# Borders between stages opened, setup reordered, five buffers of normed groups, and another order of chunks 1 and 2 in the sparse attention

## The chip, the cores and the metric

The kernel runs on the 8 cores of one Trainium2 chip, each core with one of the 8 sequences of the batch and with no exchange between them. The metric is the device time in microseconds of the slowest core. Cores 0 to 3 lie on one die, 4 to 7 on the other.

## The reference

One decoder block over 4096 tokens of width 1024, per sequence:

```python
u = rms_norm(h, attn_norm_g)
# u @ w_in is split into dq,dk,dv | nq and six key/value parts | nsa gates | merge gates
y_a = differential_attention(rope(dq), rope(dk), dv, lam)      # 4 heads x 2 scores, causal, 4096 keys
y_a = rms_norm(y_a, diff_subln_g) * (1 - lam_init) @ w_branch_a
o_c, o_s, o_w = nsa_attention(...)                             # compressed, selected (top 16 of 64 blocks), window 512
y_b = (g0*o_c + g1*o_s + g2*o_w) @ w_branch_b
h = h + (sigmoid(mg0)*y_a + sigmoid(mg1)*y_b) @ w_out
u = rms_norm(h, ffn_norm_g)
h = h + (silu(u @ w_gate) * (u @ w_up)) @ w_down               # d_ff 2816
return rms_norm(h, final_norm_g)
```

lam is exp(l0.l1) - exp(l2.l3) + 0.2, a number made from four rows of 64. The rope tables are sin and cos of position times 32 frequencies.

## The kernel before

Every engine runs a program written out by hand, and semaphores join them. There are 32 tiles of 128 tokens (t), in 8 groups of 512 (g, C). The stages, in the order of the five `*_prog` functions:

- **p0, `setup_stage`**: constants, weights of the first two heads, the angles of the rope tables on DVE (L176 to L200, once for sin and once for cos), lam on ACT, DVE and PE (L211, L202, L222, L206).
- **p2, `diff_stage`**: the differential attention. Its order is a table of slots (`diff_slots`). In slots 0 to 31 tile t is loaded (`diff_x_load`, ring of 4), squared on ACT (L545), its root taken on POOL (L365, L367), normed on DVE (L616), transposed on PE (L461), copied by ACT into `xg` (L527), projected for head 0 (L492), roped on DVE (L606 to L611), transposed again (L468) and copied (L564). `xg` holds three groups; each is stored to the scratch tensor `xTn_s` by SP when it is complete (L407) and its buffer is free when the store has landed (the wait in front of L527). From slot 35 a slot is one step of attention: two key tiles against 256 queries for both scores (L451), exp (L538), mask (L555), P times V (L512); 136 steps a head. The projections for head hd + 1 are spread over the steps of head hd, one tile in 4.25 slots, from groups that SP loads again from `xTn_s` (`load_group`, L397). What a chunk of 256 queries gives is combined, normed (L581 to L591), transposed (L476), copied (L560) and stored (L417).
- **p3a, `nsa_proj_stage`**: the projections of the sparse mixer for 32 tiles (L735), with rope on DVE (L626 to L633) and evacuation on ACT (L787 to L804).
- **p3b, `compress_stage`**: the compressed keys and values.
- **p3c, `nsa_att_stage`**: chunks C of 512 queries, three branches (CMP, WIN, SEL) and four head pairs j each: 96 chains of steps, in an order that `nsa_order` writes out. One step is QK (L1214 or L1221, masks L1229, L1234), exp (L1282), PV (L1253 or L1257). A chain collects in one of two pairs of PSUM banks (banks 4 and 5, or 6 and 7); DVE empties it (L1295 to L1315), POOL adds (L1176, L1167). `ybT` transposes a chunk's result through a pair of banks (L1274), `selT` the selection (L1266), `topk` is the selection on DVE, eight parts of four operations (the first is L1342), `qcopy` two copies of queries on POOL (L1143). For chunks 1 and 2 the order of two sequences of chains is mixed by `weave`.
- **p4, `tail_stage`**: per group of 512 tokens the gates (L1544: 8 matmuls of 512 columns) and the branch projections (L1548: 4), 16 of each, sigmoid on ACT (L1611), products on DVE (L1647, L1652), then w_out (L1564), residual (L1661) and norm; afterwards the feed forward part (L1579, L1593).

Between the stages p2, p3a, p3b, p3c and p4 stands `close`: all five engines meet before any goes on (L1781).

```python
def close(h, k):
    h.drain().then_inc(stage_done, 1)
    h.wait_ge(stage_done, 5 * k)
```

At the end of p3c, SP waits for the store of the last `ybT` before it comes to `close`; at the end of p2 for the last stores of `yaT_s`.

## Time and profile before

| what | us |
|---|---|
| median of the 2 runs | 3328.55 |
| the runs | 3528.39, 3128.7 |
| the profiled execution | 3123.07 |
| its span on the slowest core (6) | 3121.5 |
| spans of the cores | 3107.7 to 3121.5 |
| mean granted TensorE clock of the cores | 0.985 to 0.987 |
| PE busy | 2869.8 (92%) |
| ACT busy | 1681.9 (54%) |
| DVE busy | 1190.1 (38%) |

Two of the runs stand far apart: on this chip a program on all cores runs in some executions with one die at a lower clock, and 3528.39 is such a one; the profile belongs to the other kind. The stages in the span of core 6: setup to 38.5 us, norm and first head's projection to about 135, differential attention to 799.8, sparse projections 802.6 to 963, compression to 986, sparse attention to 1714.5, tail from 1717.9 to the end. How to read the rows of a timeline: start in us, duration, engine, line, operation and operands, and in square brackets how long the engine had been idle before it and what ended that. SPq is the queue that issues SP's DMAs. Granted clock 1.00 is 2.4 GHz, 0.50 is 1.2 GHz; a figure between is a stretch that has both.

### The profile page before, as it was taken

To read this page: it belongs to the slowest core of one execution; us is meant where nothing else is said; L and a number is where in the kernel's file an instruction comes from. 1 tells how busy PE (TensorE), PEld (TensorE's weight loads), DVE (VectorE), ACT (ScalarE), POOL (GpSimd) and SP (SyncE) were. 2 spreads that over 40 slices of the span, in tenths; PEclk is the share of its full clock that TensorE was granted. 3 is DMA by queue.
4 is the path that set the end of the run, shared out by engine and by line. 5 is a ranking of instruction groups with operands and counts; after the bars stand their busy time and mean duration, and the time that the engine had idled before them with its cause. 6 is when DMAs were issued, how large, how long until landed. Compare 5 with 4: busy or idle time off the path is not lost.

```text
span 3121.5 us, 65021 instructions; the slowest of 8 cores (3107.7 to 3121.5 us)
## 1 busy us (share of the span) xinstructions
PE 2869.8 (92%) x24245; PEld 1598.1 (51%) x24510; DVE 1190.1 (38%) x3098; ACT 1681.9 (54%) x2410; POOL 385.9 (12%) x533
## 2 busy tenths in 40 slices
PE   3799999999898888888887999999799999999998
PEld 2466565656556556555555444444344444444444
DVE  6754646452684433331200444444122222222222
ACT  5788787889445899999998233333111111111111
POOL 3321212110101332222110000000000000000000
PEclk9899999999999999999999999999899999999999
DMA  7874544201923200000010833434543543542531
GB/s 195 232 107 87 97 75 89 61 10 36 89 65 61 46 14 14 14 14 9 2 62 8 182 128 117 154 108 155 169 143 121 180 144 110 189 147 102 196 133 57
DMA packets 165774, 305.94 MB, mean 98 GB/s; under 512 B 84961, under 2 KB 104802, under 8 KB 157154
## 3 DMA queue, kind: packets, MB, share of 16 engines
q1 hardware_dynamic: 74450, 262.60, 24.6%
q0 software_dynamic: 91024, 39.16, 12.5%
q8 instruction: 210, 3.44, 0.5%
q14 instruction: 90, 0.74, 0.1%
HBM read 282.17 MB, written 70.25 MB: 113 GB/s over the span
## 4 chain that ended last, share of the span: by engine, by line
PE 65%; ACT 20%; DVE 7%; issue 4%; DMA 3%; SPq 0%; DVEq 0%; POOLq 0%; POOL 0%; ACTq 0%
PE banks L1579 18%; ACT arena L1282 16%; PE banks L1593 10%; PE banks L1544 7%; PE banks L512 7%; PE banks L492 4%; PE banks L451 4%; PE banks L1548 4%; PE banks L1564 3%; PE banks L1221 3%; ACT arena L538 2%; DMA arena<-wgu_s 2%; DMA arena<-x 1%; PE banks L1257 1%; DVE arena L629 1%
## 5 line engine op out<-in xcount | busy, mean ns | idle before, releaser
L1282 ACT ACTIVATE arena<-banks 128x1024 bf16<-128x1024 f32 (+1 forms) x744 | 685.3, 1017 | 34.6 <-PE banks L1234 13.5
L1579 PE MATMUL banks<-arena 128*128 128x512 bf16 x2759 | 608.6, 380 | 23.6 <-DMA arena<-wgu_s 20.6
L538 ACT ACTIVATE arena<-banks 128x1024 bf16<-128x1024 f32 (+1 forms) x544 | 523.1, 1015 | 102.3 <-PE banks L451 99.8
L1579 PEld LDWEIGHTS banks<-arena 128*128 128x128 bf16 x2816 | 275.4, 98 | 354.0 <-issue 24.1
L1221 PE MATMUL banks<-arena 128*128 128x512 bf16 (+7 forms) x1525 | 346.4, 341 | 79.0 <-ACT arena L1282 47.3
L1623 ACT ACTIVATE arena<-banks 128x512 f32<-128x512 f32 x176 | 104.7, 596 | 487.8 <-PE banks L1579 487.8
L512 PE MATMUL banks<-arena 128*128 128x129 bf16 x4224 | 325.0, 221 | 9.5 <-DVE arena L583 9.3
L512 PEld LDWEIGHTS banks<-arena 128*128 128x128 bf16 x4224 | 265.9, 98 | 83.3 <-issue 48.4
L1593 PE MATMUL banks<-arena 128*128 128x512 bf16 x1380 | 303.7, 379 | 1.5
L1257 PEld LDWEIGHTS banks<-arena 128*128 128x128 bf16 x5424 | 247.0, 97 | 112.6 <-issue 13.8
L1671 DVE TENSOR_TENSOR arena<-arena,banks 128x512 bf16<-128x512 f32 x176 | 121.0, 688 | 480.0 <-PE banks L1579 477.9
L1257 PE MATMUL banks<-arena 128*128 128x65 bf16 x5424 | 279.6, 193 | 0.9 <-issue 0.3
L1544 PE MATMUL banks<-arena 128*128 128x512 bf16 x993 | 239.5, 381 | 6.5 <-SPq L1781 5.0
L492 PE MATMUL banks<-arena 128*128 128x384 bf16 x1024 | 225.6, 334 | 0.4
L1593 PEld LDWEIGHTS banks<-arena 128*128 128x128 bf16 x1408 | 137.8, 98 | 166.1
L451 PE MATMUL banks<-arena 64*128 64x256 bf16 (+1 forms) x2176 | 211.9, 273 | 8.2 <-ACT arena L538 7.5
L1632 ACT ACTIVATE arena<-arena 128x1024 bf16<-128x1024 f32 x32 | 33.8, 1057 | 291.7 <-DVE arena L1686 291.7
L1611 ACT ACTIVATE arena<-banks 128x512 f32<-128x512 f32 x128 | 76.2, 596 | 198.9 <-PE banks L1544 197.0
L1647 DVE TENSOR_TENSOR arena<-arena,banks 128x512 f32<-128x512 f32 x128 | 87.9, 688 | 197.7 <-PE banks L1548 182.4
L1544 PEld LDWEIGHTS banks<-arena 128*128 128x128 bf16 x1024 | 99.3, 98 | 119.7 <-issue 6.5
L1221 PEld LDWEIGHTS banks<-arena 128*128 128x128 bf16 (+1 forms) x1632 | 92.2, 95 | 116.3 <-issue 105.5
L1300 DVE RECIPROCAL arena<-banks 128x8 f32<-128x8 f32 x64 | 13.3, 208 | 354.4 <-PE banks L1257 353.9
(174 smaller groups left out, 3003.0 us busy)
## 6 DMA issues: line engine op xcount, KB each, us to landing
arena<-wgu_s SPq DMA_DIRECT2D x176, 512.0 KB, 4.1
arena<-xTn_s SPq DMA_DIRECT2D x40, 1024.0 KB, 5.8
arena<-x SPq DMA_DIRECT2D x64, 512.0 KB, 4.8
h_s<-arena SPq DMA_DIRECT2D x32, 512.0 KB, 5.2
arena<-h_s SPq DMA_DIRECT2D x32, 512.0 KB, 7.5
y<-arena SPq DMA_DIRECT2D x32, 512.0 KB, 2.7
xTn_s<-arena SPq DMA_DIRECT2D x8, 1024.0 KB, 8.1
hT_s<-arena SPq DMA_DIRECT2D x8, 1024.0 KB, 3.9
```

The source lines that it names most:

```text
L451: ins = h.matmul(bk(b0 + st)[:, kk * 256:kk * 256 + w], kT[64 * st:64 * st + 64, 1, kt * 128:(kt + 1) * 128], kT[64 * st:64 * st + 64, 0, ...
L492: ins = h.matmul(bk(PJ[T])[:, 0:384], xg[n % 3][:, k, (t % 4) * 128:(t % 4 + 1) * 128], W[hd % 2][:, k, :], start=k == 0, stop=k == 7, ski ...
L512: ins = h.matmul(bk(4 + st)[:, qs * 129:qs * 129 + 129], P[i % 5][:, st, off:off + 128], dv[hd % 2][:, 2 * p + kk, 0:129], start=p == 0 an ...
L538: h.activation(out=P[i % 5][:, :, 0:w], in_=bk2(i % 2)[:, :, 0:w], func=AF.Exp, scale=0.125)._wait_ge(qk_pe, 2 * (i + 1)).then_inc(ex_a, 1)
L1221: ins = h.matmul(to, K, Q, start=i == 0, stop=mask is None, skip_group_check=True)
L1257: ins = h.matmul(bk(o + g)[:, qs * 65:qs * 65 + 65], lhsT, V[:, kt, g, 0:65], start=not begun, stop=st["last"], skip_group_check=True)
L1282: h.activation(out=P[k % 4][0:m, :, 0:hi], in_=bk2(k % 2)[0:m, :, 0:hi], func=AF.Exp, scale=0.125)._wait_ge(qk_pe, 2 * (k + 1)).then_inc(e ...
L1544: ins = h.matmul(bk(b0), c.Wmg[:, k, i * 1024 + dc * 128:i * 1024 + (dc + 1) * 128], xg[gb][:, k, :], start=k == 0, stop=k == 7, skip_grou ...
L1548: ins = h.matmul(bk(b0 + 1), Wx[:, k, dc * 128:(dc + 1) * 128], yg[gb][:, k, :], start=k == 0, stop=k == 3, skip_group_check=True)
L1579: ins = h.matmul(bk(b0 + i), wr[J % 6][:, i, k, :], hT[G % 2][:, k, :], start=k == 0, stop=k == 7, skip_group_check=True)
L1593: ins = h.matmul(bk(6 + n2), actT[:, j, qs * 128:(qs + 1) * 128], c.Wd[:, j, n2 * 512:(n2 + 1) * 512], start=j == 0, stop=j == 21, skip_gr ...
L1671: h.tensor_tensor(out=actT[:, j, :], in0=sgl[J % 3], in1=bk(2 * (J % 3) + 1), op=ALU.mult).then_inc(act_v, 1)
```

## The change

- **Setup.** Positions and frequencies are loaded first under a semaphore of their own, then x tile 0, the norm weights, x tile 1, then what lam needs. The angles wait for the first two only. The cos angle is made from the reduced sin angle (three operations where there were ten; the first table takes nine). lam comes after the angles; its exp on ACT comes after the tables; its difference (DVE), spreading (PE) and copy (DVE) stand in slots 6, 8 and 12 of p2. The weights of head 1 are loaded at slot 26, and the identity and two norm weights of the later stages at slot 76.
- **Five buffers.** The two buffers `c.nxg` of the next stage join `xg`. Groups 0 to 2 are stored at once, groups 3 to 7 in slots 42, 48, 54, 60 and 66. Head 1 projects groups 3 to 7 from the buffers where they still lie, and then 0, 1, 2, which are loaded; heads 2 and 3 go from 0 to 7 in three buffers. `ready` is the number of projected tiles that a chunk of queries has to wait for in this order.
- **Borders.** p0's PE and ACT parts are gone, and the barriers between p2 and p3a and between p3c and p4. Where an engine would overwrite something, it waits for that alone: `wait_diff_stored` (DVE and POOL, at the start of p3a), `wait_diff_read_out` (PE, second bank of tile 1), `last_transposes` (PE, ahead of the third gate of p4), `wait_last_read_out`, `wait_results_added`, `wait_results_stored`. Two barriers stay.
- **Chunks 1 and 2.** `weave` gives way to an order written out; `qcopy` of chunk 2 goes from slot 58 to slot 22 of p3c; `topk` of every chunk stands one slot closer to its last CMP chain.

```diff
     def sync(h):
-        for t in range(2):
-            diff_x_load(c, h, t)
-        h.dma_start(out=pos_i, in_=c.pos_d).then_inc(const_ld, 16)
-        h.dma_start(out=invf_b, in_=c.invf_d.partition_broadcast(128)).then_inc(const_ld, 16)
+        h.dma_start(out=pos_i, in_=c.pos_d).then_inc(pos_ld, 16)
+        h.dma_start(out=invf_b, in_=c.invf_d.partition_broadcast(128)).then_inc(pos_ld, 16)
+        diff_x_load(c, h, 0)
+        h.dma_start(out=c.gattn_b, in_=c.attn_g_d.partition_broadcast(128)).then_inc(c.gattn_ld, 16)
+        diff_x_load(c, h, 1)
         h.dma_start(out=lam_sb, in_=c.lam_d).then_inc(const_ld, 16)
-        h.dma_start(out=c.gattn_b, in_=c.attn_g_d.partition_broadcast(128)).then_inc(const_ld, 16)
         h.dma_start(out=c.g08[:], in_=c.subg_d.partition_broadcast(128)).then_inc(const_ld, 16)
         for t in range(2, c.DXR):
             diff_x_load(c, h, t)
-        h.dma_start(out=c.ident_f[:], in_=c.ident_d).then_inc(late_ld, 16)
-        h.dma_start(out=c.gffn_b[:], in_=c.ffn_g_d.partition_broadcast(128)).then_inc(late_ld, 16)
-        h.dma_start(out=c.gfin_b[:], in_=c.fin_g_d.partition_broadcast(128)).then_inc(late_ld, 16)
-        h.wait_ge(const_ld, 80)
-        h.wait_ge(late_ld, 48)
+
+    def late_loads(h):
+
+        h.dma_start(out=c.ident_f[:], in_=c.ident_d).then_inc(c.late_ld, 16)
+        h.dma_start(out=c.gffn_b[:], in_=c.ffn_g_d.partition_broadcast(128)).then_inc(c.late_ld, 16)
+        h.dma_start(out=c.gfin_b[:], in_=c.fin_g_d.partition_broadcast(128)).then_inc(c.late_ld, 16)
+
+    c.late_loads = late_loads
...
-        diff_w_load(c, h, 1)
 
     def vector(h):
         h.memset(c.eps_t[:], EPS)
         h.memset(c.mhalf[:], -0.5).then_inc(c.half_v, 1)
         h.memset(ones_row, 1.0)
-        h.wait_ge(const_ld, 80)
+        h.wait_ge(pos_ld, 32)
...
+        h.wait_ge(const_ld, 32)
...
+    def tables(h):
+        for i, dst in enumerate((c.sin_t, c.cos_t)):
+            h.wait_ge(ang_v, i + 1)
+            h.activation(out=dst, in_=tmpa[i], func=AF.Sin).then_inc(c.tab_a, 1)
+        h.wait_ge(lam_v, 1)
+        h.activation(out=lam_s[:, 2:4], in_=lam_s[:, 0:2], func=AF.Exp).then_inc(lam_a, 1)
...
-    xg = [cv.t(BF16, 8, 512) for _ in range(3)]
+    xg = [cv.t(BF16, 8, 512) for _ in range(3)] + c.nxg
...
+    def wait_diff_stored(h):
+
+        h.wait_ge(ya_st[0], 16 * 2 * NCQ)
+        h.wait_ge(ya_st[1], 16 * 2 * NCQ)
+
+    def wait_diff_read_out(h):
+
+        h.wait_ge(ov_v, 3 * 4 * NCQ)
+
+    c.wait_diff_stored, c.wait_diff_read_out = wait_diff_stored, wait_diff_read_out
+
+
+    group = list(range(NG)) + [3, 4, 5, 6, 7, 0, 1, 2] + 2 * list(range(NG))
+    buf = [n % 5 for n in range(NG)] + [3, 4] + [(n + 2) % 3 for n in range(NG + 2, 4 * NG)]
+    LD0 = NG + 5
+    tile = [4 * group[T // 4] + T % 4 for T in range(4 * NT)]
+
+    def ready(hd, cq):
+
+        return max(T for T in range(hd * NT, hd * NT + NT) if tile[T] < 2 * cq + 2) + 1
...
+            if k == NT - 6:
+                diff_w_load(c, h, 1)
...
-            h.wait_ge(xTn_st[n % 3], 16 * stored(n))
-            h.dma_start(out=xg[n % 3], in_=c.xTn_s[n % NG]).then_inc(xg_ld[n % 3], 16)
+            h.wait_ge(xTn_st[group[n]], 16)
+            if n - 3 < LD0:
+                h.wait_ge(xTn_st[group[n - 3]], 16)
+            h.dma_start(out=xg[buf[n]], in_=c.xTn_s[group[n]]).then_inc(xg_ld[buf[n]], 16)
+
+        def store_group(n):
+            h.wait_ge(xtc_a, 4 * (n + 1))
+            h.dma_start(out=c.xTn_s[n], in_=xg[buf[n]]).then_inc(xTn_st[n], 16)
 
         for k, s in enumerate(slots):
+            if k >= NT + 8 and k % 6 == 0 and (k - NT - 8) // 6 < 5:
+
+                store_group(NG - 5 + (k - NT - 8) // 6)
+            if k == NT + 44:
+                c.late_loads(h)
             if "hn" in s and s["hn"] + DXR < NT:
                 h.wait_ge(nhn_v, s["hn"] + 1)
                 diff_x_load(c, h, s["hn"] + DXR)
             if "pj" in s and s["pj"][2] == 8 and s["pj"][0] % 4 == 3:
                 n = s["pj"][0] // 4
-                if n < NG:
-                    h.wait_ge(xtc_a, 4 * (n + 1))
-                    h.dma_start(out=c.xTn_s[n], in_=xg[n % 3]).then_inc(xTn_st[n % 3], 16)
+                if n < NG - 5:
+                    store_group(n)
             if "pj" in s and s["pj"][2] == 8 and s["pj"][0] % 4 == 3:
 
                 n = s["pj"][0] // 4 + 3
-                if NG <= n < 4 * NG:
+                if LD0 <= n < 4 * NG:
...
-                    h.wait_ge(qkc_v, hd * NT + 2 * cq + 2)
+                    h.wait_ge(qkc_v, ready(hd, cq))
...
-                if t % 4 == 0 and g >= 3:
-                    h.wait_ge(pj_pe, 4 * (g - 2))
-                    h.wait_ge(xTn_st[g % 3], 16 * (g // 3))
-                h.copy(out=xg[g % 3][:, :, (t % 4) * 128:(t % 4 + 1) * 128], in_=bkb(2 + t % 2).rearrange("p (a b) -> p a b", a=8)).then_inc(xtc_a, 1)
+                if t % 4 == 0 and g >= 5:
+                    h.wait_ge(pj_pe, 4 * (g - 4))
+                    h.wait_ge(xTn_st[g - 5], 16)
...
+                    if t == 1 and bi == 1:
+                        c.wait_diff_read_out(h)
...
     def vector(h):
+        c.wait_diff_stored(h)
         h.memset(c.vs_aug[:, :, :, 64:65], 1.0)
...
-    com, win = four(2, CMP), four(2, WIN)
-    weave(four(1, SEL), com[:2] + [transposes("ybT", 0)] + com[2:] + win[:3] + [transposes("selT", 2)] + win[3:])
+    com, win, sel = four(2, CMP), four(2, WIN), four(1, SEL)
+    for f, _ in enumerate(items(sel[0], 0), 1):
+        if f == 2:
+            alone(transposes("ybT", 0), 1)
+        if f == 4:
+            alone(com[0], 1)
+    nest(win[0], 1, com[1], 3)
+    nest(sel[1], 0, com[2], 3)
+    nest(win[1], 1, com[3], 3)
+    alone(sel[2], 0)
+    alone(win[2], 1)
+    nest(sel[3], 0, transposes("selT", 2), 4)
+    alone(win[3], 1)
...
-            slots[end[(C, CMP, 3)] + 6 + (3 if C > 3 else 2) * m]["topk"] = (C, m)
-        slots[phase[C - 1] + 6]["qcopy"] = C
+            slots[end[(C, CMP, 3)] + 5 + (3 if C > 3 else 2) * m]["topk"] = (C, m)
+        slots[phase[C - 1 if C > 2 else 0] + 6]["qcopy"] = C
...
+    yb_bf = cv.t(BF16, 4, 512)
+    ybT_st = cv.t(BF16, 4, 512)
...
+                    if q == 2:
+                        c.last_transposes(h)
...
+                if n == 0:
+                    c.wait_results_added(h)
...
         def tensor_prog(h):
-            p0.tensor(h)
             p2.tensor(h)
+            p3a.tensor(h)
             close(h, 1)
-            p3a.tensor(h)
+            p3b.tensor(h)
             close(h, 2)
-            p3b.tensor(h)
-            close(h, 3)
             p3c.tensor(h)
-            close(h, 4)
             p4.tensor(h)
...
```

The five engines' programs change alike. How the rows of DVE, SP and PE move at three places:

DVE, before: from the start of the program to the first normed tile. L169 waits for all five constants; L616 is the norm.

```order
L169 TENSOR_SCALAR g<-g 128x128
L170 SCALAR_TENSOR_TENSOR arena<-arena 1x64
L172 CAST arena<-arena 128x32
L174 SCALAR_TENSOR_TENSOR arena<-arena 1x64
L176 TENSOR_TENSOR arena<-arena 128x1024
...
L200 TENSOR_SCALAR arena<-arena 128x1024
L182 TENSOR_SCALAR arena<-arena 128x1024
...
L202 TENSOR_TENSOR arena<-arena 1x1
L204 TENSOR_SCALAR arena<-arena 1x1
L206 COPY neglam<-banks 128x1
L549 MEMSET arena 128x32 x2
L616 SCALAR_TENSOR_TENSOR arena<-arena 128x1024 x5
```

DVE, after: L173 waits for positions and frequencies, L205 for lam's rows, L666 is the norm.

```order
L173 CAST arena<-arena 128x32
L175 TENSOR_TENSOR arena<-arena 128x1024
...
L197 TENSOR_SCALAR arena<-arena 128x1024
L199 TENSOR_SCALAR arena<-arena 128x1024
L201 TENSOR_TENSOR arena<-arena 128x1024
L203 TENSOR_SCALAR arena<-arena 128x1024
L205 TENSOR_SCALAR g<-g 128x128
L206 SCALAR_TENSOR_TENSOR arena<-arena 1x64
L209 SCALAR_TENSOR_TENSOR arena<-arena 1x64
L593 MEMSET arena 128x32 x2
L666 SCALAR_TENSOR_TENSOR arena<-arena 128x1024 x5
L221 TENSOR_TENSOR arena<-arena 1x1
```

What moved: twenty operations of 128x1024 stood between L176 and L202, ten for each table; now nine and three stand ahead of the first norm, and lam's two small operations behind the fifth.

SP, before: the DMAs of slots 0 to 40 from the first store of a group on. L289 loads a tile of x, L407 stores a group, L397 loads one back.

```order
L407 DMA xTn_s<-arena 128x4096
L289 DMA arena<-x 128x1024 x4
L407 DMA xTn_s<-arena 128x4096
L397 DMA arena<-xTn_s 128x4096
L289 DMA arena<-x 128x1024
L407 DMA xTn_s<-arena 128x4096
L397 DMA arena<-xTn_s 128x4096
L407 DMA xTn_s<-arena 128x4096
L397 DMA arena<-xTn_s 128x4096
L417 DMA yaT_s<-arena 128x256
```

SP, after: the same from the third store on (L302 loads a tile of x, L435 stores a group, L459 stores a result, L431 loads a group back).

```order
L435 DMA xTn_s<-arena 128x4096
L302 DMA arena<-x 128x1024 x13
L435 DMA xTn_s<-arena 128x4096 x3
L459 DMA yaT_s<-arena 128x256 x2
L435 DMA xTn_s<-arena 128x4096
L459 DMA yaT_s<-arena 128x256
L435 DMA xTn_s<-arena 128x4096
L459 DMA yaT_s<-arena 128x256 x3
L157 DMA ident_f<-ident 128x128
L158 DMA gffn_b<-ffn_norm_g 128x1024
L159 DMA gfin_b<-final_norm_g 128x1024
```

What moved: the last 13 tiles of x have no store and no load of a group between them; in the order before, the load of a group (L397), which waits for a store to land, stood ahead of the last tile of x.

PE, before: slots 61 to 66 of p3c, around the transposes of chunk 0's result (banks2 is the first pair of result banks, banks3 the second; 128x128 x8 is PV of a CMP chain, each its own chain).

```order
L1253 MATMUL banks3<-arena 128x128 x8
L1221 MATMUL banks1<-arena 128x512 x2
L1257 MATMUL banks2<-arena 128x65 x4
L1274 MATMUL banks3<-ident_bf,arena 128x128 x16
L1221 MATMUL banks0<-arena 128x512 x2
L1253 MATMUL banks3<-arena 128x128 x8
L1214 MATMUL banks1<-arena 128x512 x2
L1229 MATMUL banks1<-arena,ident_bf 128x512 x2
```

PE, after: slots 55 to 59, around the same transposes (L1244).

```order
L1331 MATMUL banks2<-arena 128x65 x8
L1288 MATMUL banks0<-arena 128x512 x2
L1303 MATMUL banks0<-arena,ident_bf 128x512 x2
L1331 MATMUL banks2<-arena 128x65 x8
L1244 MATMUL banks3<-ident_bf,arena 128x128 x16
L1295 MATMUL banks1<-arena 128x512 x2
L1308 MATMUL banks1<-arena,ident_bf 128x512 x2
L1331 MATMUL banks2<-arena 128x65 x8
L1295 MATMUL banks0<-arena 128x384
```

What moved: before, a CMP chain ended in banks3 in the slot ahead of the transposes and the next began there behind them, with one step between; now steps of a SEL chain in banks2 stand on both sides, and the four CMP chains of chunk 2 lie 4 to 8 slots apart.

## Rows read from the trace of the kernel before

**Rows 1.** The page, part 4: shares of the chain that ended last.

```profile
PE 65%; ACT 20%; DVE 7%; issue 4%; DMA 3%; SPq 0%; DVEq 0%; POOLq 0%; POOL 0%; ACTq 0%
```

**Rows 2.** Timeline of the setup, 0 to 40 us.

```profile
1.06 0.87 SPq L289 DMA_DIRECT2D arena<-x  x2
...
15.12 0.23 DVE L169 TENSOR_SCALAR g<-g 128x128 f32<-128x128 f32 x1 [13.75 <-DMA g<-diff_subln_g]
...
17.08 0.69 DVE L182 TENSOR_SCALAR arena<-arena 128x1024 f32<-128x1024 f32 x1
...
20.16 1.23 DVE L190 TENSOR_TENSOR arena<-arena 128x1024 f32<-128x1024 f32 x1
...
26.37 1.28 ACT L216 ACT_TABLE_LOAD   x1 [5.40 <-DVE arena L200]
...
37.16 1.28 DVE L616 SCALAR_TENSOR_TENSOR arena<-arena 128x1024 bf16<-128x1024 f32 x1
```

**Rows 3.** DMA issues (count, KB each, median us to landing): 1.0-1.5, 5.6-7.4, 5.4-6.0 us.

```profile
arena<-x SPq DMA_DIRECT2D x1, 512.0 KB, 4.3
...
arena<-x SPq DMA_DIRECT2D x1, 512.0 KB, 13.6
...
arena<-w_in POOLq DMA_DIRECT2D x1, 256.0 KB, 21.6
```

**Rows 4.** Timeline of PE in slots 0 to 33, 38 to 130 us.

```profile
67.58 0.61 PE L461 MATMUL banks<-ident_bf,arena 128*128 128x128 bf16 x8 [2.60 <-DVE arena L616]
...
85.72 0.61 PE L461 MATMUL banks<-ident_bf,arena 128*128 128x128 bf16 x8 [0.57 <-DVE arena L616]
...
88.98 0.61 PE L461 MATMUL banks<-ident_bf,arena 128*128 128x128 bf16 x8 [1.20 <-DVE arena L616]
...
128.91 1.01 PE L461 MATMUL banks<-ident_bf,arena 128*128 128x128 bf16 x8 [7.51 <-DVE arena L616]
```

**Rows 5.** Waits of SP's queue, 38 to 145 us: us in total, times, longest.

```profile
SPq L396 <- DMA xTn_s<-arena: 16.2, 2, 8.6
```

**Rows 6.** Timeline of the border between p2 and p3a.

```profile
799.21 0.27 PE L476 MATMUL banks<-ident_bf,arena 128*128 128x128 bf16 x2 [4.57 <-DVE arena L591]
...
802.24 0.11 DVE L753 MEMSET arena<- 128x64 bf16 x1 [2.43 <-SPq L1781]
...
802.62 10.57 PE L735 MATMUL banks<-arena 128*128 128x512 bf16 x47 [3.13 <-SPq L1781]
...
805.92 0.42 DVE L626 TENSOR_TENSOR arena<-banks,arena 128x256 f32<-128x256 f32 x1 [3.28 <-PE banks L735]
```

**Rows 7.** Timelines of ACT and PE in p3c, around slots 60 to 66.

```profile
1058.42 1.02 ACT L1282 ACTIVATE arena<-banks 128x1024 bf16<-128x1024 f32 x1 [2.14 <-PE banks L1221]
1063.06 1.02 ACT L1282 ACTIVATE arena<-banks 128x1024 bf16<-128x1024 f32 x1 [3.62 <-PE banks L1229]
...
1060.51 1.01 PE L1253 MATMUL banks<-arena 128*128 128x128 bf16 x8 [2.16 <-DVE arena L1332]
```

**Rows 8.** Timeline of the border between p3c and p4, and of p4's first group.

```profile
1706.53 1.48 PE L1257 MATMUL banks<-arena 128*128 128x65 bf16 x28
...
1711.10 1.86 PE L1274 MATMUL banks<-ident_bf,arena 128*128 128x128 bf16 x16 [3.09 <-POOL arena L1176]
...
1717.93 3.19 PE L1544 MATMUL banks<-arena 128*128 128x512 bf16 x7 [4.96 <-SPq L1781]
...
1724.43 1.89 PE L1544 MATMUL banks<-arena 128*128 128x512 bf16 x8
...
1776.80 1.29 DVE L1661 TENSOR_TENSOR arena<-banks,arena 128x512 f32<-128x512 f32 x2 [3.14 <-DMA arena<-x]
```

**Rows 9.** DMA issues of the border, 1700 to 1760 us.

```profile
arena<-w_down POOLq DMA_DIRECT2D x2, 2816.0 KB, 44.9
```

**Rows 10.** Busy us of each engine, TensorE clock, DMA share, GB/s, in two stretches.

```profile
1060.00:1100.00 40.00, 35.74 (x513) 23.20 (x516) 19.77 (x67) 35.38 (x39) 13.89 (x11) 0.93 0.09 22
...
1730.00:1750.00 20.00, 19.89 (x92) 9.07 (x93) 8.23 (x12) 4.39 (x8) 0.00 (x0) 1.00 1.07 166
```

216 lines of the change are left out of this document (106 added, 110 removed).

## The prediction

> **What bounds the kernel now.** I read the page first, its chain of waits above all. PE holds 65% of the chain that ended last, ACT a fifth [rows 1]. ACT's share is the exponentials of the two attentions. The change touches neither: it removes no matmul and no exponential, and takes eight operations of DVE away. So what it can win is time in which nobody on the chain works. I then looked for such time in the timelines, at each place that the diff touches: the setup, the 32 tiles of the first head's projection, the border after the differential attention, chunks 1 and 2 of the sparse attention, the border ahead of the tail. In each group the reader should look at the bracket behind a row, the idle time ahead of it, and at what ended it. Last I took the clock of two stretches.
>
> **Setup.** Before, DVE stands until 15.12, when all five constants are there, does both tables and lam's small work, and norms tile 0 at 37.16 [rows 2]. That norm is the head of everything that follows. Three parts go.
> - The wait. Positions and frequencies are now the first DMAs of SP. The trace has no landing for them alone. The first load of the queue, 32 times as large, landed 4.3 us after its issue at 1.06 [rows 2, 3]: 5.4. The other end is that they land no sooner than the five did, at 15.1. I take 5.4, since they stand ahead of every large load of their queue: 9.7 us less. At the far end it is 0.
> - The operations. 20 operations of 1024 columns become 12. Gone are six of the short kind (0.69, with the gap to the next 0.77) and two of the long kind (1.23, with the gap 1.30) [rows 2]: 4.6 + 2.6 = 7.2 us.
> - lam. Twenty operations from 17.08 on, 14 at 0.77 and 6 at 1.30, end at 35.7; the norm starts at 37.16, so lam's way over ACT, DVE, PE and back costs 1.5 us. It goes. Its operations on DVE come back in slots 6 and 12 beside the norms, where DVE has no room: I put them at 0.8, about what four small operations and two drains take of those 1.5.
>
> Norm weights, lam's rows and the x tiles must be there by 18.6. With ten large loads queued at once the last of x took 13.6 us [rows 3]; head 1's weights and the two late norm weights are no longer among them, so I hide them all. Setup: 9.7 + 7.2 + 1.5 - 0.8 = **17.6 us less**, between 7.9 and 19.
>
> **First head's projection.** Its pace is about 2.6 us a tile: the starts at 85.72 and 88.98 are 3.26 apart, with 0.63 more idle in the second than the 0.57 of a tile without trouble [rows 4]. DVE sets that pace (each tile's transpose waits for its norm, L616) and nothing in the change makes DVE faster. What goes are the waits above it. The largest is 7.51 at 128.91, 6.9 more than 0.57 [rows 4]: SP stood for the landing of a store (16.2 us in two waits, 8.6 the longer [rows 5]) to load a group, with the last tile of x behind it. In the order after, no store and no load of a group stands among the last 13 tiles. Four rows are like 88.98 (idle 1.20, 1.24, 1.58, 0.78; 2.5 more than 0.57 together), while 1 MB stores ran beside the loads of x; groups 3 to 7 are no longer stored there, so they go. The 2.60 at 67.58 [rows 4] stays: groups 0 to 2 are stored as before. The clock falls in the long wait, the transposes after it take 1.01 and not 0.61; with the projections behind them I count 0.5. So 6.9 + 2.5 + 0.5 = 9.9 less.
>
> Against it stands what is new on POOL at slot 26, the three DMAs of head 1's weights, which took 21.6 us to land at the start [rows 3], now beside the last x tiles. Tile t + 4 is issued when t is normed and needed three tiles on, 7.8 us. If it takes 13.6, as the last x did among the weights [rows 3], the pace breaks by 5.8 once; if as long as alone, 4.3, by nothing. I take 1.5, nearer to nothing, because those 13.6 us had four x tiles and the norm weights in the same queue. Result **8.4 us less**, between 4.1 and 10.
>
> The Trainium skill (DMA: Bandwidth & Descriptors, Queues, rings and completion order) states that each DMA engine takes turns between the queue rows that have work, a packet at a time. By that rule x does not stand behind the weights, the 1.5 falls away and the kernel ends at 3079; the row with 13.6 does not separate the two queues and so neither bears it out nor speaks against it.
>
> The five late stores run in slots 42 to 66, under attention steps that wait for ACT and PE; five groups of head 1 are not loaded at all, so that queue has less to do. Cost nothing; if the cover fails, PE waits for a group at tile 52 and it shows as L536 behind a load. `ready` gives slot 186 for the fifth chunk of head 1, whose last tile is due at 183: nothing, at worst one slot, 0.9.
>
> **Border to the sparse projections.** PE does the last transposes at 799.21, which wait for DVE's norm, and starts to project at 802.62 behind the barrier [rows 6]. Without it, it starts at 799.6. DVE sets the pace of that stage; its first rope waits for PE, at 805.92, and moves as much. DVE has to wait for the store of the last result itself, and its row at 802.24 bounds that landing [rows 6]; PE's first eight matmuls end at about 802.7, after it. **3.0 less**, and no less than 2.5.
>
> **Chunks 1 and 2.** ACT waits 2.14 and 3.62 us at 1058 and 1063, since PE waited at 1060.51 for DVE to empty the banks of the transposes, between two CMP chains in the same banks [rows 7]. The new order has SEL steps on both sides. 5.8 go. New are `topk` 11 slots later, with two slots between its last part and `selT`, and POOL's two copies at slot 22 between its additions; I put 0.8 for them. **5.0 less**; at worst the new order waits as the old did (0), at best 6.5.
>
> **Border to the tail.** The last PV ends at 1708.0, the gates begin at 1717.93, and the third gate at 1724.43 [rows 8]. Now two gates come straight after the PV. A matmul at full clock takes 19.89 / 92 = 0.216 [rows 10], twelve of them 2.6; so 5.2, then 16 transposes, 1.1 warm where they took 1.86 [rows 8], and the third gate at 1714.4: 10.0 less. The transposes need POOL's last addition, which was through at 1711.0 (they started at 1711.10, behind it), and now stand at 1713.3: no wait. What is late next is x for tile 3: DVE waited 3.14 for it at 1776.80 [rows 8] beside w_down, which takes 44.9 us to land in the median of its two halves [rows 9] and still starts after the last store. With p4 10 us earlier it is met again, and the gates of group 1 stand behind DVE. I put 1.5 (nothing to 5). **8.5 less**, between 5 and 10.
>
> **Sum.** 17.6 + 8.4 + 3.0 + 5.0 + 8.5 = 42.5. The profiled execution took 3123.07, so **3080.6 us**. Of the two runs shown the one at 3128.7 is of the same kind, 0.2% above the profiled one; the other and with it the median (3328.55) are not, and I compare with neither.
>
> **Rivals.**
> - *The start stays full* (0.20). Positions, or the norm weights behind them, land late because weights, mask and x fill the DMA engines. For it: the constants took until 15.12, small as some are. Against: they stood behind x, here they lead. Setup then gives 7.9 and not 17.6: 3090.
> - *x stays late* (0.12). The stalls of the first 32 tiles were of x itself, not of the stores, and head 1's weights make new ones. For it: 67.58, only one store in. Against: 128.91 is a wait of SP for a store by name. That part then gives 1 us: 3088.
> - *The stall moves in p3c* (0.05): `selT` waits for the later `topk`, PE stands about 5 us, and what was won there is lost twice: 3091.
> - *The clock* (0.04), on the other side. PE works on with fewer pauses, and the chip might grant it less. Chain time on PE is 65% of 3121.5 [rows 1], 2029 us. The gain is gone when the mean clock falls from 0.985 by 2.1%, to 0.965. If the 0.93 of 1060 to 1100 held throughout [rows 10], it would cost 2029 x (0.985 / 0.93 - 1) = 120 us: 3200. Against: 1730 to 1750 has PE busy without a pause at 1.00 [rows 10], and 0.93 stands right after two waits.
>
> **How the numbers follow.** My case has 0.59. Its own range is 3070 to 3090: setup and the tail can each miss by 3 to 5, and two executions of one kind lie up to 0.2% apart (3123.07 and 3128.7), 6 us. The best ends of the five parts (19 + 10 + 3 + 6.5 + 10) give 3075, the first three rivals 3088 to 3091. With 9 us for scatter and for what I have not seen below and 11 above, the range is 3066 to 3102. What a measurement of this kernel can tell from no change is about 2%, 62 us: below 3061 or above 3185. The first takes a gain that I have not seen, since the best ends add up to 3075: 0.05; the clock gives the second: 0.04; 0.91 within.
>
> **What would show it.** First norm of DVE at 18 to 19 us; PE's 32 transposes at 2.6 us each with one gap of about 2, the last before 105; the first projection of p3a (L788 of the kernel after) straight behind the last transposes of p2; no ACT wait over 1.5 us in slots 52 to 70 of p3c; PE without a pause over 1 us at the start of the gates. Wrong I am if the first norm comes after 25 us, if x waits add up to over 8 us there, or if the mean clock is below 0.975.

## The result, and the profile after

The kernel after takes 3097.5 us in the median of 11 runs (lowest 3094.32), the kernel before 3129.46 in the median of 10 beside it; the ratio is 0.9901, with a 95% interval of 0.9889 to 0.9913. By the ratio that is 31 us less. The interval stays clear of 1, but the step is below the 2% from which a kernel counts as faster, so it counts as the same. Forecast were 3080.6 us, 42.5 less, in a range of 3066 to 3102. The direction was right and 3097.5 lies in the range, but 16.9 us above the forecast. Some 12 of them are in the sum. The rest is in its base: 3123.07, the one execution profiled, is lower than every one of the ten runs beside the result, which begin at 3125.0. The question is where the 12 went. Some executions of most kernels here, and of the kernel before beside them, ran with one die at a lower clock; ratios leave them out, and where they pull a median, I give the lowest times.

To find the 12 us I cut both executions at the same instructions of PE and took the mean of all 8 cores, each read from its own timeline:

| stretch on PE | before | after | difference | forecast |
|---|---|---|---|---|
| start to first transposes of a tile | 37.85 | 19.98 | -17.9 | -17.6 |
| first to last of the 32 transposes | 90.03 | 86.43 | -3.6 | |
| from there to the last transposes of the differential attention | 669.15 | 666.11 | -3.0 | (with the row above) -8.4 |
| to the first sparse projection | 2.84 | 0.29 | -2.6 | -3.0 |
| projections and compression, to the first score | 184.18 | 183.83 | -0.4 | 0 |
| sparse attention, first score to last PV | 719.61 | 721.08 | **+1.5** | -5.0 |
| to the first gate | 9.85 | 0.19 | -9.7 | |
| first to last gate | 444.61 | 449.65 | **+5.0** | (with the row above) -8.5 |
| the rest, to the last w_down matmul | 948.59 | 949.27 | +0.7 | 0 |

The start is as forecast. Timeline of the kernel after, DVE and then PE (start, duration, engine, line, operation; in brackets the idle time ahead and what ended it):

```profile
5.12 0.18 DVE L173 CAST arena<-arena 128x32 f32<-128x32 int32 x1 [3.73 <-DMA arena<-invf]
5.37 1.23 DVE L175 TENSOR_TENSOR arena<-arena 128x1024 f32<-128x1024 f32 x1
...
17.33 0.69 DVE L203 TENSOR_SCALAR arena<-arena 128x1024 f32<-128x1024 f32 x1
...
20.08 1.01 PE L505 MATMUL banks<-ident_bf,arena 128*128 128x128 bf16 x8 [20.08 <-DVE arena L666]
```

DVE begins at 5.12 and not at 15.12 [rows 2], and its tables end at 18.0. In the tiles that follow, SP's long wait is gone, but ACT still waits for x and PE with it. The waits of ACT, the longer pauses of PE, and POOL's rows at head 1's weights:

```profile
25.82 1.06 ACT L589 ACTIVATE arena<-arena 128x1024 bf16<-128x1024 f32 x1 [1.68 <-DMA arena<-x]
...
46.50 1.06 ACT L589 ACTIVATE arena<-arena 128x1024 bf16<-128x1024 f32 x1 [2.52 <-DMA arena<-x]
...
102.26 1.06 ACT L589 ACTIVATE arena<-arena 128x1024 bf16<-128x1024 f32 x1 [0.71 <-DMA arena<-x]
...
50.52 0.61 PE L505 MATMUL banks<-ident_bf,arena 128*128 128x128 bf16 x8 [2.76 <-DVE arena L666]
64.96 0.61 PE L505 MATMUL banks<-ident_bf,arena 128*128 128x128 bf16 x8 [1.60 <-DVE arena L666]
95.09 0.73 PE L505 MATMUL banks<-ident_bf,arena 128*128 128x128 bf16 x8 [1.96 <-DVE arena L666]
106.52 0.61 PE L505 MATMUL banks<-ident_bf,arena 128*128 128x128 bf16 x8 [1.40 <-DVE arena L666]
...
88.47 0.74 POOL L397 TENSOR_TENSOR arena<-arena,mhalf 128x1 f32<-128x1 f32 x1
89.17 2.72 POOL L297 DMA_DIRECT2D arena<-w_in  x3
91.96 0.35 POOL L395 TENSOR_SCALAR arena<-arena 128x1 f32<-128x1 f32 x1
```

The 7.51 of [rows 4] has no successor. The seven waits of ACT on this core add up to 8.0 us. The same waits behind the first transposes add up to 7.4 to 11.1 us on the eight cores, over 8.0 on six of them, where the kernel before has 14.3 to 16.9. New is that POOL issues weights for 2.72 us at 89.17, and the square root of the next norm (L395, L397) stands behind that: PE's pause at 95.09.

The border to the sparse projections works as planned, 0.32 us in place of the barrier [rows 6]:

```profile
774.52 0.44 PE L520 MATMUL banks<-ident_bf,arena 128*128 128x128 bf16 x2 [4.57 <-DVE arena L641]
775.28 4.92 PE L788 MATMUL banks<-arena 128*128 128x512 bf16 x16 [0.32 <-issue]
```

The sparse attention is where the sum failed. The stall of [rows 7] is gone, no wait of ACT there is over 0.91 us any more. But 45 us earlier, at slot 22, there is a larger one. POOL, DVE, PE and ACT of the kernel after, and the window around it (PE, PEld, DVE, ACT and POOL busy; then the granted clock as a share of full speed, DMA share, GB/s):

```profile
982.73 1.26 POOL L1224 TENSOR_TENSOR arena<-arena 128x512 bf16<-128x512 f32 x1 [1.76 <-DVE arena L1382]
1001.63 1.88 POOL L1191 COPY arena<-arena 64x2048 bf16<-64x2048 bf16 x1 [17.64 <-issue]
1003.67 1.89 POOL L1191 COPY arena<-arena 64x2048 bf16<-64x2048 bf16 x1 [0.16 <-issue]
1005.79 4.93 POOL L1224 TENSOR_TENSOR arena<-arena 128x512 f32<-128x512 f32 x4 [0.23 <-issue]
...
1007.15 0.69 DVE L1382 TENSOR_TENSOR arena<-banks,arena 128x512 f32<-128x512 f32 x1 [10.73 <-POOL arena L1224]
...
1008.27 0.60 PE L1331 MATMUL banks<-arena 128*128 128x65 bf16 x8 [8.50 <-DVE arena L1367]
...
1009.99 1.02 ACT L1349 ACTIVATE arena<-banks 128x1024 bf16<-128x1024 f32 x1 [9.16 <-PE banks L1308]
...
998.00:1018.00 20.00, 10.77 (x131) 6.71 (x132) 4.07 (x11) 9.37 (x11) 9.96 (x7) 0.74 0.13 24
```

Read it from the top: POOL finishes an addition at 984.0 and starts chunk 2's first copy 17.64 us later. `issue` says that it waited for nothing that the profile counts as a releaser. Four additions have queued up by then, DVE waits for the first of them to give its buffer back, PE for DVE, ACT for PE. PE is busy for 10.8 of 20 us, and its clock is granted at 0.74. Ahead of the copy stands a drain. The view of line L1190 has these drains of the sequencer (count, then min, median and max in ns):

```profile
L1190 POOLq DRAIN  x12: 1296/1815/18827, 982.7 to 1442.9; - x12
```

One of twelve took 18.8 us (it is counted from 982.7, so the addition of 1.26 us is in it). What POOL had under way then were its own loads of the gate and branch weights (line, operation; then from the view of DMA issues, KB each and us to landing):

```profile
958.73 2.81 POOL L1442 DMA_DIRECT2D arena<-w_in  x4 [21.30 <-DVEq L1854]
961.49 0.81 POOL L1444 DMA_DIRECT2D arena<-w_branch_a  x1
962.26 0.79 POOL L1445 DMA_DIRECT2D arena<-w_branch_b  x1
...
arena<-w_branch_b POOLq DMA_DIRECT2D x1, 1024.0 KB, 39.0
```

962.26 + 39.0 = 1001.3: the last of them lands 0.4 us before the copy starts. On core 1 it lands at 998.56 and the copy starts at 998.91, on core 4 at 998.54 and 998.93, on core 7 at 1003.1 and 1003.49. On each of the eight cores the six loads land one after another in their order of issue.

The kernel before had such drains too, at its barriers. Its line L1781 is the drain of `close`; on core 6 the longest one of POOL starts at 854.46:

```profile
L1781 POOLq DRAIN  x4: 1354/3793/9122, 797.4 to 1709.6; - x4
...
855.74 0.53 POOL L709 DMA_DIRECT2D arena<-E  x1
```

It ends at 863.58, and this load of `E`, the last that POOL had under way, lands at 863.34.

At the tail PE goes on without a pause, as planned, but tile 3's x is late, as [rows 8] showed it before, only more so:

```profile
1680.59 1.67 PE L1614 MATMUL banks<-arena 128*128 128x512 bf16 x7 [0.16 <-issue]
...
1685.55 1.06 PE L1244 MATMUL banks<-ident_bf,arena 128*128 128x128 bf16 x16
...
1736.48 0.33 SPq L1540 DMA_DIRECT2D arena<-x  x1
...
1746.02 1.29 DVE L1734 TENSOR_TENSOR arena<-banks,arena 128x512 f32<-128x512 f32 x2 [10.35 <-DMA arena<-x]
...
1750.03 3.57 PE L1614 MATMUL banks<-arena 128*128 128x512 bf16 x8 [5.13 <-DVE arena L1718]
```

SP issues that x at 1736.48, it is there at 1746.0, 9.5 us later; DVE waits 10.35, PE 5.13, and the eight matmuls behind take 3.57 where 1.89 is usual. All eight cores show it: DVE waits 8.27 to 10.35 us and PE 3.04 to 5.13, on each core 5.2 us less than DVE. That 5.2 is the slack of PE at this place.

In the kernel before the same x was hardly beside w_down. POOL issues the second half of w_down at 1720.3, SP issues the x at 1772.42 (core 6):

```profile
DMA to landing us min/median/max: 37.1/44.9/52.7
...
1772.42 0.33 SPq L1472 DMA_DIRECT2D arena<-x  x1
```

1720.3 + 52.7 = 1773.0: w_down had landed 0.6 us after that x was issued, and the x took 4.2 us. On the other cores w_down lands between 1.3 us before and 0.3 us after the x is issued, and the x takes 4.5 to 5.7. In the kernel after, w_down lands at 1751.35, 5.5 us behind the x, which takes 8.0 to 9.8 us on the eight cores. Counted from the first gate, the x is issued at 54.5 us in the kernel before and at 55.9 in the kernel after, but w_down lands at 55.1 and at 70.8: it is issued behind the store of the last result, and that did not come forward by as much as the gates.

### The profile page after: what moved, and what is told of

It is laid out like the page before. It is cut to its first block, busy times and chain, and to the rows that moved or that the text cites. A ratio compares the mean times of both kernels' runs of the same rounds, so it can differ in the third digit from the quotient of the medians.

```text
span 3092.4 us, 64971 instructions; the slowest of 8 cores (3077.4 to 3092.4 us)
## 1 busy us (share of the span) xinstructions
PE 2867.7 (93%) x24243; PEld 1598.6 (52%) x24510; DVE 1183.7 (38%) x3090; ACT 1681.2 (54%) x2409; POOL 389.1 (13%) x533
## 4 chain that ended last, share of the span: by engine, by line
PE 64%; ACT 18%; DVE 7%; issue 5%; DMA 4%; SPq 1%; POOLq 0%; POOL 0%; DVEq 0%; ACTq 0%
PE banks L1650 17%; ACT arena L1349 15%; PE banks L1664 10%; PE banks L556 7%; PE banks L1614 7%; PE banks L536 5%; PE banks L495 4%; PE banks L1618 4%; PE banks L1635 3%; PE banks L1295 3%; ACT arena L582 2%; DMA arena<-wgu_s 2%; DMA arena<-x 1%; PE banks L1331 1%; DVE arena L679 1%
## 5 line engine op out<-in xcount | busy, mean ns | idle before, releaser
L556 PE MATMUL banks<-arena 128*128 128x129 bf16 x4224 | 326.4, 222 | 10.8 <-DVE arena L633 9.3
L788 PE MATMUL banks<-arena 128*128 128x512 bf16 (+1 forms) x752 | 144.0, 349 | 1.1 <-issue 0.3
```

The costliest lines, as they stand in the source:

```text
L556: ins = h.matmul(bk(4 + st)[:, qs * 129:qs * 129 + 129], P[i % 5][:, st, off:off + 128], dv[hd % 2][:, 2 * p + kk, 0:129], start=p == 0 an ...
L788: ins = h.matmul(bk(3 * b + bi)[:, 0:cn], xg[g % 2][:, k, (t % 4) * 128:(t % 4 + 1) * 128], Wn[:, k, c0:c0 + cn], start=k == 0, stop=k == ...
```

## The experiments

All are against the kernel after unless said otherwise; "stage" is a row of the table above, mean of 8 cores.

**1. Chunk 2's copies back at slot 58.**

```
-        slots[phase[C - 1 if C > 2 else 0] + 6]["qcopy"] = C
+        slots[phase[C - 1] + 6]["qcopy"] = C
```

> The changed kernel, with chunk 2's two copies on POOL (QS, L1191) back from slot 22 to slot 58, where they stood before the change; the new order of the score pairs stays. Theory (the copy is what p3c lost): POOL doesn't stop for 17.6 us at 1001, the waits DVE 10.7, PE 8.5 and ACT 9.2 at 1007 to 1010 go, and the stage from first score to last value matmul falls from 721.1 us to about 714 (mean of cores); the time falls from 3097.5 us to 3090, 3087 to 3092. Rival (the weave's stall moves back): POOL's pause is hidden at slot 22 but its copies at slot 58 meet the crossing again, and a wait of 2 to 4 us comes back near 1055 to 1063, so that only 4 us or less are won, 3093 or more. Rival (the 17.6 us lie beside other work): no change, within 2 us.

Measured: 3088.22 us, ratio to the kernel before 0.9869 [0.9855, 0.9883] (after: 0.9901). The sparse attention takes 711.9 us, 9.2 less than after. POOL's row there:

```profile
1019.40 1.88 POOL L1191 COPY arena<-arena 64x2048 bf16<-64x2048 bf16 x1 [0.74 <-issue]
```

No stall comes back at the crossing, so the first rival is out. The copy at slot 22 cost 9.2 us, and the new order was worth 7.7 against the kernel before.

**2. Copies at slot 22, gate and branch weights at slot 30.** It asks what the drain waited for.

```
-        gate_weight_loads(c, h)
         h.wait_ge(c.E_ld, 32)
-        for s in slots:
+        for k, s in enumerate(slots):
+            if k == 30:
+                gate_weight_loads(c, h)
```

> The changed kernel, with chunk 2's copies still at slot 22, but the six loads of the gate and branch weights (L1442 to L1445) issued at slot 30 in place of slot 0. It tells why POOL stood before the first copy. Theory A (the drain ahead of the copy waits until the transfers that POOL itself issued at 959 to 962 have landed, the last 39 us later): with none under way the first copy starts within 1 us of the addition before it, DVE, PE and ACT don't wait, and the time falls by the same 7 to 9 us as with the copy moved back, to about 3089; POOL instead loses the issue time of the six loads, some 3 us at slot 30. Theory B (the copy itself or something else at slot 22 is slow, whatever is under way): POOL still stands 15 us or more before 1001.6, and the time stays within 2 us of 3097.5.

Measured: 3107.87 us, ratio 0.9931 [0.9917, 0.9945], 10 us more than after. Both theories missed the time (3089 and 3097.5). On what POOL does at slot 22, which is what they were asked, they can be told apart:

```profile
982.15 1.27 POOL L1225 TENSOR_TENSOR arena<-arena 128x512 bf16<-128x512 f32 x1 [1.76 <-DVE arena L1383]
983.59 1.88 POOL L1192 COPY arena<-arena 64x2048 bf16<-64x2048 bf16 x1 [0.18 <-issue]
...
989.63 2.90 POOL L1443 DMA_DIRECT2D arena<-w_in  x4
...
1010.36 0.74 POOL L951 DMA_DIRECT2D arena<-cmask  x1
...
1034.18 0.61 PE L1289 MATMUL banks<-arena 64*128 64x512 bf16 x2 [18.82 <-DMA arena<-cmask]
...
arena<-cmask POOLq DMA_DIRECT2D x1, 256.0 KB, 23.7
```

With none of its transfers under way POOL starts the copy 0.18 us after the addition, so theory A held. What I had not counted is the mask of the next chunk, which POOL loads too: 256 KB issued at 1010.36 land 23.7 us later, at 1034.05, behind 6 MB issued at 989.6 to 994, of which the last lands at 1032.78, and PE waits 18.82 us for it. The stage is 733.1 us, 21.2 more than the 711.9 of experiment 1, most of it that wait.

**3. The same question without that trap.** Copies at slot 22, weights at slot 640, behind POOL's last copy and last mask; w_down and head 1's weights later as in 4 and 5.

> The changed kernel with w_down and head 1's weights later as in the kernel of the three edits, but chunk 2's copies left at slot 22 and the loads of the gate and branch weights moved to slot 640, behind the last copy and the last mask load of POOL. Theory A (a drain of POOL waits for the transfers that POOL has under way): the copies at slot 22 start within 1.5 us of the addition before them, no engine waits there, no mask load stands behind the weights as in the run with slot 30 (where PE waited 18.8 us for it), and the sparse attention takes 711 to 713 us: time as with the three edits, about 3082. Rival (copies beside the first chunk's additions cost something themselves): 3 to 4 us of copying among the additions give DVE a wait of 1 to 3 us, 714 or more, 3084. If theory A is wrong: POOL still stands 15 us, 721 us, 3091.

Measured: ratio 0.9845 [0.9827, 0.9862], lowest times 3079.10, 3080.66 and 3082.17. The stage takes 711.8 us, and the copy at slot 22 is at

```profile
982.73 1.88 POOL L1192 COPY arena<-arena 64x2048 bf16<-64x2048 bf16 x1 [0.18 <-issue]
```

The copies cost nothing at slot 22; the drain with loads under way did, all of it.

**4. w_down at tile 8 of the tail.**

```
-        for kq in range(2):
-            h.dma_start(out=c.Wd[:, 11 * kq:11 * kq + 11, :], ...
         for t in range(NT):
             e = t % 8
             h.wait_ge(sq_a, t + 1)
+            if t == 8:
+                for kq in range(2):
+                    h.dma_start(out=c.Wd[:, 11 * kq:11 * kq + 11, :], ...
```

> The changed kernel, with the two loads of w_down issued by POOL once the norm of tile 8 is asked for, in place of the start of the tail. Theory (the 11.3 MB read beside the first x loads delays tile 3's x): DVE's wait for x at 1746 falls from 10.35 us to under 2, PE's pause of 5.1 there to under 1.5, and the slow clock after it is spared; the gates take 445 us in place of 449.5 and the time falls by 3 to 6 us, to about 3093. Rival (the store of h's tile 0 and the ring of three buffers set tile 3's arrival by themselves): the wait stays at 5 us or more and the time within 1.5 us. Rival (it only moves): the load lies beside x of tiles 9 to 14, a wait of some us comes up there, and nothing is won.

Measured: 3093.2 us, ratio 0.9882 [0.9868, 0.9896]. The gates take 446.6 us, 3.1 less. Tile 3 no longer waits long, but tile 11 does, the second rival in part: DVE 5.55 to 8.16 us on the eight cores (core 0 shown), and PE behind it 1.8 to 2.4 us on three of them:

```profile
1862.37 1.29 DVE L1735 TENSOR_TENSOR arena<-banks,arena 128x512 f32<-128x512 f32 x2 [7.76 <-DMA arena<-x]
```

**5. Head 1's weights at slot 34** (`if k == NT + 2` for `NT - 6`).

> The changed kernel, with head 1's weights (three loads of 128 columns of w_in, L297) issued by POOL at slot 34, behind the last norm, in place of slot 26. Theory (they cost the first projection POOL's 2.7 us of issue and DMA time beside x): the pauses of PE's transposes at 95.1 (1.96 us) and 106.5 (1.40) go, the 32 transposes take about 83.5 us in place of 86.4, and the time falls by 2 to 3 us if the weights still arrive before slot 41. Rival (too late): PE waits for them at slot 41, 1 to 5 us, and the sum is no gain or a loss. Rival (x alone sets the pace): the pauses stay where they are, within 0.5 us.

Measured: 3093.56 us, ratio 0.9882 [0.9868, 0.9896]. The 32 transposes take 83.6 us in place of 86.4, the stretch behind them the same 666.0. The pause of 95.09 is 0.74 now:

```profile
93.40 0.61 PE L505 MATMUL banks<-ident_bf,arena 128*128 128x128 bf16 x8 [0.74 <-DVE arena L666]
95.99 0.61 PE L505 MATMUL banks<-ident_bf,arena 128*128 128x128 bf16 x8 [0.57 <-DVE arena L666]
```

The weights cost 2.9 us at slot 26 by this pair of runs. The four profiles that have them there (after, 1, 2, 4) give 85.6 to 87.0 us for the 32 transposes, the four with the weights at slot 34 and nothing else changed there (3, 5, 6, 10) give 83.5 to 84.9: 2.3 between the means.

**6. Edits 1, 4 and 5 together.**

> The changed kernel with three of the edits so far together: chunk 2's copies at slot 58, w_down issued at tile 8 of the tail, head 1's weights at slot 34. Each has won time in a stage of its own (mean of cores: 9.2 us of the sparse attention, 3.1 of the gates, 2.9 of the first 32 transposes). Theory (the losses are separate, none hides another): the stages keep these lengths, 711.9, 446.6 and 83.5 us, and the time is 3097.5 - 15.2 = about 3082, 3079 to 3086. Rival (the next late thing takes over, as w_down beside a later part that has now moved): less than 11 us in all, 3087 or more.

Measured: 3081.7 us, ratio 0.9846 [0.9831, 0.9862]. Stages 711.7, 446.7 and 83.5 us: the three losses are separate. Edit 4's wait at tile 11 is there as before: DVE 5.7 to 8.2 us on the eight cores, PE over 1 us on five of them, 2.5 at most.

**7. Five buffers for x tiles on top of 6** (`c.DXR = 5`).

> The kernel of the three edits, with a fifth buffer for x tiles (DXR = 5), so that each load is issued one tile earlier. With head 1's weights gone from slot 26, ACT still waits for x 1.7, 3.2 and 2.0 us in the first 22 tiles, each time behind a 1 MB store of a group or the first weights. Theory (the transfers are late by less than one tile's 2.6 us, the mean rate suffices): the waits for x fall below 1 us together, the 32 transposes take 81 to 82 us in place of 83.5, and the time falls by 2 us to about 3080. Rival (the DMA engines are full there, 0.8 to 1.0 busy): one more load under way only makes all of them slower, the waits stay, no change. Rival on the other side: at the start a fifth x delays the weights or the norm weights, the first transposes or projections come 1 to 2 us later.

Measured: 3081.81 us, ratio 0.9845 [0.9829, 0.986]. The 32 transposes take 81.8 us, 1.7 less, but the stretch behind them 666.4 in place of 665.4; in the time no difference shows.

**8. Groups 3 to 7 stored at once, on top of 6.** One part of the change is undone.

```
-                if n < NG - 5:
+                if n < NG:
                     store_group(n)
```
The five late stores, slots 42 to 66, are left out.

> The kernel of the three edits, with the stores of groups 3 to 7 issued at once, as each group is complete (slots 19 to 35), in place of slots 42 to 66; the five buffers and the skipped loads stay. It takes one part of the change away. Theory (the prediction's 2.5 us for four small waits beside the stores, and the 7 us wait of SP, which belonged to a load and not to a store): the stores beside x cost 2 to 6 us of x waits, the 32 transposes take 86 to 90 us in place of 83.5, the time goes up by as much; no wait of 7 us comes back, since no group is loaded. Rival (stores beside x cost nothing, only the load of a group did): 83.5 as before and the same time, within 1.5 us.

Measured: lowest times 3087.04 and 3089.23, against 3080.21 and 3080.47 of 6; no ratio was taken. The 32 transposes take 88.3 us, 4.8 more, and ACT's waits for x behind the first transposes 12.0 to 13.6 us on the cores, where 6 has 5.9 to 8.5. The two longest pauses of PE are these. The first has its like in 6 (2.81), which stores groups 0 to 2 at once too; the second has none:

```profile
50.32 1.01 PE L502 MATMUL banks<-ident_bf,arena 128*128 128x128 bf16 x8 [3.13 <-DVE arena L663]
...
99.01 0.61 PE L502 MATMUL banks<-ident_bf,arena 128*128 128x128 bf16 x8 [3.15 <-DVE arena L663]
```

Stores of 1 MB beside x cost time here; storing five of them late is worth 4.8 us. The wait of 7 us doesn't come back with them, so it belonged to the load of a group, as SP's wait in [rows 5] says by name.

**9. The new order of chunks 1 and 2 alone, on the kernel before** (copies at slot 58).

> The kernel before with one part of the change alone: the new order of the chunks 1 and 2 of the sparse attention (and the later topk), with chunk 2's copies at slot 58 as before; setup, projections, stores and both borders as they were. Theory (the order wins what the runs with the copy moved back showed, 7.8 us against the kernel before, by itself): that stage falls from 719.6 us to about 712 (mean of cores), all others keep their lengths within 1 us, and the time goes down by 7 to 8 us. Theory of the prediction (only the two waits of 2.14 and 3.62 us go): 5 to 6 us, the stage takes 714. Rival (part of those 7.8 us comes from the stages ahead, which the change also altered): less than 4 us.

Measured: lowest 3118.36 of 13 runs, against 3125.96 of 17 for the kernel before; ratio 0.9987 [0.9959, 1.0016], an interval too wide for so small a step. The stage says more: 713.5 us against 719.6, 6.1 less, near the prediction's 5.8 and not the 7.8 of this run's own theory. But it is one profile, and its 32 transposes, which no edit touched, took 91.9 us against 90.0. Part of the other 1.7 of experiment 1 may be clock: from 1025 to 1045 this run was granted 0.91 on core 0, where the run of experiment 1 had 1.00 in that place:

```profile
1025.00:1045.00 20.00, 18.22 (x248) 11.17 (x245) 6.76 (x20) 18.03 (x20) 5.74 (x6) 0.91 0.11 16
```

Why it was granted less there stays open.

**10. w_down between the groups, on top of 6:** its halves at tiles 7 and 11.

> The kernel of the three edits, with the two halves of w_down issued by POOL at tiles 7 and 11 of the tail, the last tile of a group each, in place of both at tile 8, the first of one. At tile 8 the load met the x of the group's fourth tile: DVE waited 7.76 us for it at 1862 and PE 2.03 and 1.14, with matmuls at the slower clock after it. Theory (w_down costs time only where it lies beside the x load of a fourth tile, which SP issues some 10 us before it is needed; behind a group's last tile there are some 40 us of gates without such a load): no wait of DVE for x over 2 us in the tail, PE without a pause over 1 us after the first two gates, and the gates take 443 to 444.5 us (mean of cores) in place of 446.6: 2 to 3 us less, about 3079. Rival (half of w_down lasts into the next group, or delays the next group's xTn): the pause comes up at another group, 446 us or more and no gain.

Measured: 3077.82 us, ratio 0.9846 [0.9832, 0.9859]. The gates take 443.7 us, 3.0 less than in 6. DVE's waits for x in the tail are at most 2.0 us on every core, and PE has no pause over 1 us there. The ratio doesn't show the gain (0.9846 both times), as the intervals are 0.13% wide on each side, 4 us; the stage does.

**11. The same with five buffers for x.**

> The same with the fifth buffer for x tiles in the first projection (DXR = 5). Theory: the two gains are in stages that don't touch each other; the first 32 transposes take 82 us (83.5 without), the gates as in the run beside it, and the time is 1 to 2 us lower, about 3078, the lowest of all runs. Rival (what the fifth buffer wins in the first 32 tiles is lost behind them, as the stage after was 1.0 us longer with it in the run with the ring of five): no difference, within 1 us.

Measured: 3077.12 us (lowest 3074.02), ratio 0.9836 [0.9823, 0.985]: the lowest of all. The 32 transposes take 82.0 us, the gates 443.7. It beats the kernel before by 1.6% and the kernel after by about 0.7% (0.9836 / 0.9901); against 10 it can't be told apart.

## Why the prediction's sum was off by 12 us

The measured time is in the range, but not by the argument for it. 3097.5 lies above the 3070 to 3090 of the main case and above what the three rivals with a cost give (3088 to 3091); it is covered by the 11 us added on top for what was not seen. Two terms were mis-sized, the copies by 8.4 us and the late x by 4.5, and the base of 3123.07 was a low one.

**Setup** (forecast -17.6, measured -17.9): right. DVE began at 5.12, forecast 5.4, the operations took 12.9 us, and the first norm came at 18.6. What lam's late operations cost (forecast 0.8) is not measured by itself; they stand in the 32 transposes. The rival *the start stays full* is out.

**First head's projection** (-8.4, measured -6.6 over both stretches). Without head 1's weights at slot 26, 6 has 90.0 to 83.5 and 669.15 to 665.4, 10.2 in all, against the 9.9 of the text; but that they agree is luck. In the 32 transposes 9.4 were to go and 6.5 went, since x still makes ACT wait 5.9 to 8.5 us there. Behind them 0.5 was forecast for the clock and 3.7 went. Most of that is the clock all the same: from the last transposes of a tile to the first attention step it was 5.75 us on core 6 of the kernel before, where after the 7.51 wait the granted clock was 0.57 and two projections took 2.77 and 2.03, not 1.46. It is 3.36 at 1.00 on core 0 of the kernel after. Mis-sized was the price of head 1's weights, **2.9 in place of 1.5** (5; 2.3 by the means). The text looked at x alone. POOL's own 2.72 us of issue, with the square root of a norm behind them, was on the path: it made the pause at 95.09, 1.4 more than a tile's 0.57. The early stores cost as I thought, or more: 4.8 us for five (8) where I had read 2.5 from four pauses.

The prediction named x waits over 8 us there as a sign of being wrong. Six of the eight cores have it (8.5 to 11.1, the other two 7.4 and 8.0), so the rival *x stays late* was half true: the waits fell by about 6 us and not to nothing. The fifth buffer for x (7) cuts them to 1.5 to 4.2 and the 32 transposes by 1.7.

The Trainium skill (DMA: Bandwidth & Descriptors, Queues, rings and completion order) states that each DMA engine takes turns between queue rows, a packet at a time. The tail agrees with that: x on SP's queue, issued 42 us after the second half of w_down on POOL's, landed in 9.4 us and 5.5 us ahead of it. But the prediction's sentence that by this rule the cost falls away was a wrong reading. Beside w_down x takes about twice as long (4.2 to 5.7 in the kernel before), and here that is the loss.

**Border to the projections** (-3.0, measured -2.6): right.

**Chunks 1 and 2** (-5.0, measured +1.5). The step that failed is "POOL's two copies at slot 22 between its additions; I put 0.8". The 5.8 for the order were right (6.1 alone, 7.7 with the rest). The 0.8 was **9.2** (1). I priced the copies and passed over the drain ahead of them, which stood in the code, and I did not ask what POOL had under way at slot 22. The copies of the kernel before came at slot 58, when all of it had landed. Yet its trace had the price: POOL's two drains of `close` with loads just issued took 8.8 to 11.1 and 4.9 to 5.8 us on the eight cores, each ending 0.1 to 0.3 us behind the last landing. A bound from both sides would have needed the landing of those loads as its upper end. That the stall would move within this stage was a rival at 0.05, but for `topk` and `selT`, at which no wait of that size shows.

**Border to the tail** (-8.5, measured -4.6). The first part is right: from the end of the last PV to the third gate it was 16.4 us and is 6.0, 10.4 less against 10.0. The late x of tile 3 was named, but put at **1.5 where it costs 6.0**: with w_down out of its way the gates take 443.7 and not 449.65 (10), and the two stretches together would be 10.6 less. The step that failed is the reading that DVE's 3.14 stood "beside w_down". On every core w_down had landed when that x was issued, or did within 0.6 us. The change left the x where it was against the gates, but moved w_down's landing 12 to 16 us later against them. In the mean of the cores the store that SP waits for ahead of the x took 8.0 us and not 6.9, and the x 9.0 and not 4.9. These 5.3 us are what DVE's wait grew by, from 4.0 to 9.3 (3.14 and 10.35 are single cores). PE has 5.2 us of slack there; the rest reached it, and the slow clock came on top (granted 0.50 from 1750.0 to 1753.6).

**The clock** rival didn't come up (0.987 to 0.990 on all cores, forecast not below 0.975).

The parts add up: 1.8 too much for the projection, 0.4 for the border, 6.5 for the sparse attention, 3.9 for the tail, less 0.3 for setup, and 0.3 in stages that were to stay, makes the 12.6 between 42.5 forecast and 29.9 in the stages. How much a stage scatters between profiles shows where no edit touched it: 933.3 to 936.3 us in the thirteen from the first up-projection to the last w_down matmul, and 711.7 to 712.5 in the seven sparse attentions with the new order and without the stall. So terms of a few tenths are not shown singly.

## What to carry to other kernels

When a step moves on an in-order engine, list what that engine has started and not finished at the new place, and what stands behind the step's own issue time: here 0.8 us of copies became 9.2, and issue put at nothing cost 1.4. A bulk load belongs where no small, urgent load is issued during its whole time under way, not just where it starts; a load put off to "a quiet place" met the same small load two groups on (4) or blocked the next one of its own queue (2). And a gain at a border moves everything behind it closer to transfers that don't move, so look up what lands when, count what it will meet there, and price a hidden wait by its slack (here 5.2 us), not by its present length.
